# RWKV chunk pairs: the closing products of the two pairs weigh a whole step of the side instead of half a step

### What does this kernel compute?

```
def step(state, inp):
    r_t, w_t, k_t, v_t, kk_t, a_t = inp
    sa = jnp.einsum('bhij,bhj->bhi', state, -kk_t)
    state = (state * w_t[:, :, None, :]
             + sa[..., None] * (kk_t * a_t)[:, :, None, :]
             + v_t[..., None] * k_t[:, :, None, :])
    return state, jnp.einsum('bhij,bhj->bhi', state, r_t)
...
y = ((y - mean) * lax.rsqrt(var + RWKV_LN_EPS)).reshape(bsz, seq, W) * ln_w + ln_b
bonus = jnp.sum(r * k * r_k, axis=-1, keepdims=True) * v
y = (y + bonus.reshape(bsz, seq, W)) * gate
```

### What was edited?

In each of the four functions of a pair (PE, DVE, ACT, POOL) the last yield, behind the closing products, goes from half a step to a whole one. No instruction is added or removed; the numbers of products stay as they are.

```diff
@@ pair_g
             yield 0.5
             yield 0.5
-            yield 0.5
+            yield
```

### Where does the old version spend its time?

One profiled execution on the slowest core, in us unless ns is written; L12 is line 12 of the kernel. 1 busy time (PEld: TensorE's weight loads), 2 busy tenths in 40 slices (PEclk: granted clock), 3 DMA queues, 4 the chain that ended last, 5 costly groups with the idle time before them and its releaser, 6 DMA issues.

```text
span 3091.8 us, 52305 instructions
## 1 busy us (share of the span) xinstructions
PE 2991.5 (97%) x21930; PEld 2648.7 (86%) x21930; DVE 2095.9 (68%) x2868; ACT 1414.9 (46%) x1977; POOL 240.8 (8%) x201
## 2 busy tenths in 40 slices
PE   8999899998999999999999999998999999999998
PEld 7898888887888888888888899888877888888887
DVE  6485873744755688888878985545667666666666
ACT  5343442533544573544445454444435445454443
POOL 1100321120100100000000310010010000000002
PEclk9999999999999999999999999999999999999999
DMA  7554566765744668888888877744434665655564
GB/s 253 168 159 144 159 195 190 236 189 190 241 146 151 214 189 275 281 273 278 276 276 273 275 234 226 225 123 155 130 117 152 190 194 172 200 188 183 179 188 132
DMA packets 527580, 619.94 MB, mean 201 GB/s; under 512 B 19450, under 2 KB 443541, under 8 KB 525984
## 3 DMA queue, kind: packets, MB, share of 16 engines
q1 hardware_dynamic: 518672, 586.31, 61.1%
q0 software_dynamic: 3344, 23.78, 2.2%
q10 hardware_dynamic: 5328, 6.49, 0.6%
HBM read 608.12 MB, written 8.39 MB: 199 GB/s over the span
## 4 chain that ended last, share of the span: by engine, by line
PE 79%; DVE 5%; ACT 2%; issue 1%; POOL 0%; DMA 0%; ACTq 0%; POOLq 0%; DVEq 0%
PE psum L600 37%; PE psum L601 19%; PE psum L569 3%; PE psum L571 3%; PE psum L572 3%; PE psum L634 2%; PE psum L636 2%; PE psum L637 2%; DVE wlo L526 1%; PE psum L1819 1%; PE psum L701 1%; PE psum L2508 0%; PE psum L2050 0%; PE psum L2269 0%; PE psum L2032 0%
## 5 line engine op out<-in xcount | busy, mean ns | idle before, releaser
L519 ACT ACTIVATE whi<-wraw 128x1024 fp32r<-128x1024 f32 (+1 forms) x948 | 977.9, 1034 | 988.0 <-PE psum L601 693.2
L526 DVE TENSOR_TENSOR wlo<-wraw,whi 128x1024 fp32r<-128x1024 f32 (+1 forms) x948 | 1153.8, 1232 | 237.2 <-ACT whi L519 236.5
L600 PE MATMUL psum<-g,whi 128*128 128x512 f32 x2816 | 998.1, 397 | 10.5 <-DVE g L2548 4.1
L600 PE MATMUL psum<-h,whi 128*128 128x512 f32 x2240 | 791.0, 395 | 3.7 <-DVE wlo L526 2.7
L601 PE MATMUL psum<-g,wlo 128*128 128x256 f32 x2816 | 790.2, 281 | 0.0
L600 PEld LDWEIGHTS psum<-g,whi 128*128 128x128 f32 x2816 | 530.7, 188 | 139.0 <-issue 8.4
L601 PE MATMUL psum<-h,wlo 128*128 128x256 f32 x2240 | 635.5, 284 | 0.0
L601 PEld LDWEIGHTS psum<-g,wlo 128*128 128x128 f32 x2816 | 531.2, 189 | 0.5
L600 PEld LDWEIGHTS psum<-h,whi 128*128 128x128 f32 x2240 | 421.9, 188 | 100.7 <-DVE wlo L526 3.3
L601 PEld LDWEIGHTS psum<-h,wlo 128*128 128x128 f32 x2240 | 423.2, 189 | 0.1
L569 PE MATMUL psum<-h,whi 128*128 128x256 f32 x1040 | 304.8, 293 | 23.8 <-DVE h L953 13.8
(11 more groups left out here) (476 smaller groups left out, 3237.7 us busy)
## 6 DMA issues: line engine op xcount, KB each, us to landing
wraw<-in_ffn_w SPq DMA_DIRECT2D x256, 512.0 KB, 5.0
wraw<-in_w_in SPq DMA_DIRECT2D x204, 512.0 KB, 3.7
wraw<-in_ada_w SPq DMA_DIRECT2D x192, 512.0 KB, 4.3
wraw<-in_ffn_w_up SPq DMA_DIRECT2D x160, 512.0 KB, 3.7
wraw<-in_w_out SPq DMA_DIRECT2D x64, 512.0 KB, 3.6
wraw<-in_ffn_w_down SPq DMA_DIRECT2D x64, 512.0 KB, 4.5
wraw<-in_xattn_wk SPq DMA_DIRECT2D x32, 512.0 KB, 4.2
wraw<-in_xattn_wv SPq DMA_DIRECT2D x32, 512.0 KB, 5.2
```

Of the source, the lines that this page charges most:

```text
L519: e.activation(high(i), raw(i), ACT.Copy).then_inc(*hi.up(i))
L526: e.tensor_tensor(low(i), raw(i), high(i).bitcast(F32), SUB).then_inc(*lo.up(i))
L600: e.matmul(both_of(g, j), w_hi[:, kk, s:s + 128], X[:, k, :], start=k == 0, stop=False, skip_group_check=True)
```

### How fast was the old version?

| what | value |
|---|---|
| median of 3 runs | 3091.39 us (3088.72 to 3093.36) |
| the profiled execution's own time | 3093.68 us |
| its span | 3091.8 us |
| PE busy | 2991.5 us, 97% of the span |
| DVE busy | 2095.9 us, 68% |
| ACT busy | 1414.9 us, 46% |
| mean granted TensorE clock | 0.988 of full speed |

### Did it help?

New time over old: 1.0015, so close to no change.

The kernel after took 3093.92 us (median of 20 runs, 3090.27 to 3099.93), the kernel before 3090.09 (20 runs, 3085.77 to 3095.10). The medians lie 3.8 us apart. The ratio is 1.0015, 95% interval 1.0008 to 1.0022: slower by 4.6 us, between 2.5 and 6.8. That lies within the 0.2% that I had called no change, and the time within the range (3086.5 to 3098.5), but +4.6 us is four times the +1.1 of my sum. One of its terms is badly off. That 3093.9 comes within 1.4 us of my 3092.5 is in part luck: the sum was put on a median of three runs, 3091.4, which over 20 runs is 3090.1.

What follows compares the result with a forecast made beforehand. PE was busy 97% of the span, so order matters only where PE stands still, partly for late instructions, or runs at its lower clock. Terms -1.1 - 1.0 + 0.4 + 0.9 + 0.8 + 1.1 = +1.1 gave 3092.5 us, range 3086.5 to 3098.5.

Steps and rivals of the forecast that it cites:

- a: First half's closing products: L701 between the groups fills part of the 3.0 us instruction stop; -1.1 us, ends 0 and -4.7.
- b: Second half's closing products: L701 ahead of the 1.75 us stop shortens it; -1.0 us, ends 0 and -3.2.
- c: Start of the second half: less work ahead of L1706, so a new wait; +0.4 us, ends 0 and 1.5.
- d: Second half's first products: wait of 3.2 us on L1524 (+0.9) and half a clock fall (+0.8).
- e: End of the side: waits of 1.1, 1.6 and 2.4 become one of 5.6 us at W6; +1.1, ends 0 and 2.6.
- N: Rival: the stops in both halves' closings stay, a and b are nil; +3.2 us, 3094.6; chance 0.20.
- F: Rival: both halves' stops go with their lower clock; -6.4 us, 3085.0; chance 0.12.
- S: Rival: packets run dry once more, at the second half's second closing group; +7.9 us, 3099.3; chance 0.18.

Runs made afterwards that it cites:

- paid_back: The change with the pairs' empty steps at weight 0.5, so against before only L701 moves, between the first half's closing groups; 3087.95 us, ratio 0.9996.
- after again: A second profile of the kernel after, nothing changed; 3093.8 us.
- more_products: Kernel before with the first half's small products at L1819 done twice, 256 instructions more ahead of the closing products; 3099.18 us, one run.
- first_half: Kernel before with the four last yields a whole step in the first half only; 3088.44 us, ratio 1.0000.
- apart: Kernel after with a chunk step put back between the two pairs' first products in the second half; 3090.63 us, ratio 1.0006 against before.
- after_short: Kernel after with the second half's reciprocal L1541 replaced by a multiplication by 1.0; 3086.59 us, ratio 0.9989 against before.
- best: Kernel before with a whole chunk step and L701 between the first half's closing groups, and the second half's last yields whole; 3083.57 us, ratio 0.9983.
- chunk_between: Kernel before with a whole chunk step and L701 between the first half's closing groups, second half unchanged; 3091.43 us in one run beside 3090.24.

### Why was the prediction right in its time and wrong in one step?

*a, first half's closings: mechanism right, too small.* The stop went from 3.0 to 1.5 us, where I had looked for about 2. PE goes on at nearly the same time after the half's first L1849: 10.7 us in both profiles of before, 10.3 and 10.2 in those of after, 9.8 in paid_back. L701 fills the wait. What I undervalued is the clock: behind the shorter stop the lower level didn't come at all. From that L1849 to the end of both groups and one L701 it is 14.55 us before (518.48 to 533.03) and 11.8 after (522.60 to 534.38): -2.8, not -1.1, and -2.9 between the two second profiles.

*b, second half's closings: not shown.* The stop became 1.3 us and moved ahead of L701, so L701 couldn't fill it; what went was the lower level behind it. But before has executions without that level too. The gain lies within what the same kernel does by itself.

*c, start of the second half: right.* Predicted a wait of 0.4 us on L1549, measured 0.5 twice.

*d, first products of the second half: the step that failed.* The forecast was a wait of 3.2 us on L1524 in place of 2.3, and half a fall of the clock: +1.7. Measured +5.4. I had held DVE's chain fixed: L1524 done 41.4 us after L1706 starts. It isn't fixed, because splits for the chunk steps stand in the same list. DVE before:

```profile
597.43 1.77 DVE L526 TENSOR_TENSOR wlo<-wraw,whi 128x1024 fp32r<-128x1024 f32 x1 [1.70 <-ACT whi L519]
599.83 6.55 DVE L1511 RECIPROCAL rmb<-rmb 128x1024 f32<-128x1024 f32 x1
607.68 1.23 DVE L1517 SCALAR_TENSOR_TENSOR rld<-rld,rkk 128x1024 f32<-128x1024 f32 x1
```

DVE after, then PE after at the two waits:

```profile
605.80 1.23 DVE L526 TENSOR_TENSOR wlo<-wraw,whi 128x1024 fp32r<-128x1024 f32 x1 [3.58 <-ACT whi L519]
607.66 6.55 DVE L1511 RECIPROCAL rmb<-rmb 128x1024 f32<-128x1024 f32 x1
622.23 1.21 DVE L1524 TENSOR_TENSOR rk<-psum,rk 128x1024 f32<-128x1024 f32 x1
```

```profile
579.83 1.97 PE L1706 MATMUL psum<-rtw,rbt 96*128 96x256 f32 x8 [0.48 <-DVE rk L1549]
616.88 0.30 PE L1801 MATMUL psum<-mats,rld 128*128 128x128 f32 x1 [1.59 <-DVE rld L1517]
623.50 0.33 PE L1801 MATMUL psum<-mats,rld 128*128 128x128 f32 x1 [3.73 <-DVE rk L1524]
```

The reciprocal starts 25.7 us after L1706 before and 27.8 after, because the split ahead of it (605.80) waits 3.6 us for ACT's high part. That part is late by ACT's own list: before, it stands ahead of two copies for the chunk step (L1940), after, behind them. ACT before, then two lines of ACT after:

```profile
596.34 1.05 ACT L519 ACTIVATE whi<-wraw 128x1024 fp32r<-128x1024 f32 x1
```

```profile
602.85 0.47 ACT L1940 ACTIVATE stage<-psum,rc 128x256 f32<-128x256 f32 x1
604.71 1.06 ACT L519 ACTIVATE whi<-wraw 128x1024 fp32r<-128x1024 f32 x1 [0.46 <-ACT stage L1940]
```

The copies and the issues of their transfers hold it up by 1.9 us (602.85 to 604.71). In after again the reciprocal starts 28.8 us after L1706. So the chain is 2.2 and 3.1 us longer. Before, PE reached the first pair's products (609.51) only 0.6 us after L1517 ended (608.91). 2.2 less 0.6 is the new wait of 1.6, and 3.1 less 0.6 the 2.5 of the second profile. The waits at this place are then 5.3 and 5.2 us instead of my 3.2, +3.0 over before. The clock fell fully behind them, 1.7 us in the first profile (4 us at 0.57) and more in the second (0.52 over 10 us, part of it in the wait). The slack of 0.6 us at L1517 was readable before the run, and so was the new order on ACT; the prediction follows neither. The half of the clock's price was a compromise between two rows.

*e, end of the side: right.* I expected L1754 9.2 us after W1 and L1759 4.5 after that, without a wait, and one wait of 5.6 us at W6 with the lower level behind it. The timeline of after has W1 at 743.06, and:

```profile
752.33 1.89 PE L1754 MATMUL psum<-rld,mats 128*128 128x256 f32 x8
756.85 1.89 PE L1759 MATMUL psum<-rkk,mats 128*128 128x256 f32 x8
759.92 6.55 DVE L1541 RECIPROCAL ric<-ric 128x1024 f32<-128x1024 f32 x1 [3.31 <-ACT ric L1654]
773.55 0.79 PE L600 MATMUL psum<-h,whi 128*128 128x512 f32 x1 [5.75 <-DVE wlo L526]
```

Those are 9.3, 4.5, 5.75, and 0.56 as the granted clock from 770 to 777 us. b and e together measured +0.7 where I had +0.1, within the 3.5 us by which this stretch differs between two executions of before. So the waits came as forecast; the size of the sum isn't shown.

**My own tests.** I had called the prediction wrong if PE's waits on DVE from 600 to 790 us grew by more than 5 us. They grew from 4.9 to 11.4, by 6.5: by my own test the account was wrong, and the surplus is d. The issue waits from 500 to 790 us went from 5.7 to 5.2, well within 3. By the table, the first stretch gained 1.1 us more than my terms, which paid for part of d's surplus (+3.7). The range was wide enough to hold the time without that. Of the rivals, N (the stops stay) has the nearer sum: its +3.2 lies within the measured 2.5 to 6.8, my +1.1 doesn't. But it comes there by the wrong road: the first half's stop got shorter by half, and the packets of q8 show what ends such stops. F (both go with their clock) gave the wrong time, 3085.0 (its sum also leaves out the 0.8 and 0.9 us of the clock in d and e without a reason), though it was right about the clock in a. S (packets run dry in one more place) didn't occur here, but more_products shows that it can, with 256 instructions.

### What carries over to other kernels?

When a table of weights shifts one list against another, follow each engine's list to the shifted place, the splits of the main products on the helper engine included, and what stands ahead of them on the engine that feeds it. The duration of a chain on a shared engine isn't a constant that moves along with its start. Take the slack of every product at the place, not of the latest alone. A shift of half the size, or in one half only, can gain where the whole loses: try them one at a time. Where a wait is put down to no engine, compare its end with the packets of the instruction queue.

### What did the runs show of the hardware?

Every wait of PE that the profile calls "issue" from 500 to 790 us, 49 in 14 profiles, ended 1.2 to 1.7 us after a packet of the instruction queue had ended. Spreading the dense products didn't remove such a stop of 3.0 us: with 1 us of products put ahead it was 1.1 to 1.8 us (after, after again, first_half, paid_back, apart, after_short), and with a whole chunk step and L701 ahead it was 1.9 and 1.7 us, some 15 products behind the dense groups (best, chunk_between). The clock's price is not steady: behind a stop of 3.0 us TensorE ran at 1.2 GHz for some 3.4 us in both profiles of before; behind 1.1 to 1.6 us in the first half it didn't in four profiles (after, after again, paid_back, apart). In between it goes either way: behind 1.83 us at that place it did (after_short), behind 1.78 it didn't (first_half). In the second half it did behind 1.65 us (after_short) and didn't behind 1.89 (more_products).
